# Inputs ahead of weights, modulation rows in four column groups, and w_k taken part by part

### Which function is being tuned?

```python
# modulation: six rows of 1024 for c; the first two also for the context vector c_ctx
sh1x, sc1x, g1x, sh2x, sc2x, g2x = split(silu(c) @ w_ada + b_ada, 6)
sh1c, sc1c, ...                  = split(silu(c_ctx) @ w_ada + b_ada, 6)
hc = rms_norm(ctx, norm1_g) * (1 + sc1c) + sh1c      # 256 context positions x 1024
hx = rms_norm(x,   norm1_g) * (1 + sc1x) + sh1x      # 256 positions x 1024
k, v, lr = (hx or hc) @ w_in[...]                    # 512, 1024 and 32 columns, for both
u, vs, q, r, ga, gb = hx @ w_in[...]                 # q: 512 columns, the others 1024
log_decay = log_sigmoid(lr @ w2 + b2) / 16           # "logits", two directions x 4 heads
o = chunked gated linear attention(q, k, v, log_decay), both directions
x = x + g1x * mixer(...); later: x = x + g2x * conv_ffn(rms_norm(x, norm2_g) * (1 + sc2x) + sh2x)
```

### Which lines change?

The context and x are loaded ahead of the modulation weights, and w_k and the rank weights between the parts of the modulation weights. The eight products of one modulation part go to four 32-column groups of the array and leave four partial sums on partitions 0, 32, 64 and 96; the product that turns them to feature order (`two_rows`) also adds them. The mean squares are summed by TensorE (eight products for each of two inputs) and no longer by VectorE. w_k and the rank projection run k by k, each k as soon as its activations and its weight part are there, and the modulation parts 1 to 3 stand between them. w_k, w_q and all of w_v go through the slots by blocks of features. The logits move from beside w_v to the second half of w_q. Of the 16 steps of the later rows, VectorE takes 6 ahead of the decays (15 before), 5 ahead of the scores and 5 behind the normed vs; their second operand moves from PSUM to SBUF.

```diff
 
         adab = [at(f"adab{i}", [P, KD, 4 * P], arena + o_) for i, o_ in enumerate((69632, 36864))]
-        modrow = at("modrow", [2, 2, 4 * P], arena + 4096)
-
-        ADA_RING = [5, 6, 0, 1, 2, 3, 4, 5, 6, 0, 1, 4, 0, 1, 4, 1]
+        modrow = at("modrow", [P, 2, 4 * P], arena + 4096)
+        r_both = at("r_both", [P, 2 * N1], arena)
+        silu_c = [at("silu_c0", [P, 4 * P], area_r), at("silu_c1", [P, 4 * P], arena + 86016)]
+
+        IN_S, IN_VX, IN_VC, IN_H, IN_KD, IN_KS = range(6)
+        ADA_RING = [IN_S, IN_VX, IN_VC, IN_S, IN_VX, IN_VC, IN_H, IN_S, IN_H, IN_S, IN_H,
+                    IN_KD, IN_KS, IN_KD, IN_KS, IN_KD]
...
@@ -535,22 +543,32 @@
             small(c2[:], a["c2"], first_in)
             small(ident[:], a["ident"], first_in)
 
+            def group_block(g, j):
+
+                u, ks_ = SLOTS * g, slice(2 * j, 2 * j + 2)
+                if g:
+                    sp.wait_ge(block_lo, 8 * (g - 1) + 2 * j + 2)
+                sp.dma_start(w_raw[:, :, ks_], a["s0"][u:u + SLOTS, :, ks_].rearrange("o p k m -> p o k m")) \
+                    .then_inc(landed[j], 16)
+
+            n_pv = PV["norm1_g"] + KD
+            small(averages[:, 0], a["averages"][:, 0], ctx_in)
+            small(ctxt[:], a["ctx"], ctx_in)
+            small(pv[:, 0:n_pv], a["pv"][:, 0:n_pv], x_in)
+            small(x[:], a["x"], x_in)
             for j in range(4):
                 if j >= 2:
                     sp.wait_ge(ada_done, j - 1)
                 for half in range(2):
                     ks_ = slice(4 * half, 4 * half + 4)
                     sp.dma_start(adab[j % 2][:, ks_], a["w_ada_first"][j][:, ks_]).then_inc(ada_in[j % 2][half], 16)
-                    if j == 1 and half == 0:
-                        small(ctxt[:], a["ctx"], ctx_in)
+                    if half == 0:
+                        group_block(0, j)
                 if j == 0:
-                    small(averages[:], a["averages"], ctx_in)
-                    small(pv[:], a["pv"], ctx_in)
-                elif j == 1:
-                    small(x[:], a["x"], x_in)
-            for s in range(SLOTS):
-                stream_unit("s0", s, s)
-            small(wlr[:], a["w_lr"], small_in)
+                    small(wlr[:], a["w_lr"], wlr_in)
+                elif j == 2:
+                    small(averages[:, 1:], a["averages"][:, 1:], small_in)
+                    small(pv[:, n_pv:], a["pv"][:, n_pv:], pv_rest_in)
             small(csil[:], a["c"].partition_broadcast(P), small_in)
             small(gla_masks[:], a["gla_masks"], small_in)
 
@@ -597,53 +615,55 @@
                             sp.wait_ge(lo_ready, u - 3)
                             stream_unit(name, u, u % SLOTS)
 
-                    def group_blocks(g):
-
-
-                        u = GROUP0 + SLOTS * g
-                        for j in range(4):
-                            ks_ = slice(2 * j, 2 * j + 2)
-                            sp.wait_ge(block_lo, 8 * (g - 1) + 2 * j + 2)
-                            sp.dma_start(w_raw[:, :, ks_], a[name][u:u + SLOTS, :, ks_].rearrange("o p k m -> p o k m")) \
-                                .then_inc(landed[j], 16)
-
-                    sp.wait_ge(std_ready, 2)
-                    sp.wait_ge(ada_done, 3)
+                    for j in range(3):
+                        group_block(1, j)
+                    sp.wait_ge(ms_ready, 1)
                     ada_rows(0)
-                    ada_rows(1)
-                    slot_units(4, 5)
-                    ada_rows(2)
-                    slot_units(5, 6)
-                    ada_rows(3)
-                    slot_units(6, 7)
-                    ada_rows(4)
-                    slot_units(7, 8)
-                    ada_rows(5)
-                    sp.wait_ge(ada_done, 4)
-                    ada_rows(6)
+                    group_block(1, 3)
                     sp.wait_ge(cleared, 1)
                     for i in range(3):
                         for d in range(2):
                             r0 = 2 * RANK * i + RANK * d
                             small(w2[r0:r0 + RANK, d], a["gla_w2"][d], w2_in)
+                    sp.wait_ge(split_ready, 8 * S_X + KD)
+                    ada_rows(1)
+                    ada_rows(2)
+                    for j in range(4):
+                        group_block(2, j)
+                        if j < 3:
+                            ada_rows(3 + j)
+                    sp.wait_ge(z_done, 2 * HG)
+                    ada_rows(6)
+                    group_block(3, 0)
                     ada_rows(7)
-                    slot_units(8, 10)
-                    ada_rows(8)
-                    slot_units(10, 12)
-                    for p in range(9, 12):
-                        ada_rows(p)
-                    slot_units(12, 16)
-                    for p in range(12, 16):
-                        ada_rows(p)
+                    for j in range(1, 4):
+                        group_block(3, j)
+                    for j in range(4):
+                        group_block(4, j)
+                    sp.wait_ge(csil_ready, 3)
                     small(sguw[:], a["sgu_w"], stage_in)
-                    for g in range(1, GROUPS):
-                        group_blocks(g)
+                    for j in range(4):
+                        if j < 3:
+                            ada_rows(8 + j)
+                        group_block(5, j)
+                    for j in range(4):
+                        group_block(6, j)
                     slot_units(28, 32)
                     sp.wait_ge(kd_ready, 2)
                     small(rows[:, 0], a["sgu_ln_g"].partition_broadcast(P), stage_in)
                     small(rows[:, 1], a["sgu_ln_b"].partition_broadcast(P), stage_in)
                     small(rows[:, 2], a["sgu_b"].partition_broadcast(P), stage_in)
-                    first = 8
+                    sp.wait_ge(sc_done, 4)
+                    sp.wait_ge(kt_done, 8)
+                    ada_rows(11)
+                    ada_rows(12)
+                    slot_units(32, 36)
+                    ada_rows(13)
+                    slot_units(36, 38)
+                    ada_rows(14)
+                    slot_units(38, 40)
+                    ada_rows(15)
+                    first = 10
                 pieces = [(first, n // 4, 0)]
                 if "a_in" in parts:
 
...
             pe.wait_ge(warm, 1)
-            for _ in range(16):
+            for _ in range(8):
                 mm(banks[0][:, 0:P], part_sum[:, 0:P], part_sum[:, 0:P], start=True, stop=True)
             pe.wait_ge(first_in, 32)
             pe.wait_ge(csil_ready, 1)
 
-            def mod_rows(j, behind=None, beside=None):
-
-                if j >= 2:
-                    pe.wait_ge(modrow_ready, j - 1)
+            def mean_square(i):
+
+                for k in range(KD):
+                    pe.wait_ge(sq_ready, 8 * i + k + 1)
+                    ins = mm(banks[(4, 0)[i]][:, 0:N1], over_d, (sq, sqx)[i][:, k, 0:N1], start=(k == 0), stop=(k == KD - 1))
+                ins.then_inc(ms_ready, 1)
+
+            def mod_rows(j):
+
+
+                if j:
+                    pe.wait_ge(modrow_ready, j)
                 for k in range(KD):
                     if k % 4 == 0:
                         pe.wait_ge(ada_in[j % 2][k // 4], 16 * (j // 2) + 16)
-                    ins = mm(banks[6 + j % 2][0:2, :], c2[:, k], adab[j % 2][:, k], start=(k == 0), stop=(k == KD - 1))
-                    if k == behind:
-                        beside()
+                    g = 32 * (k % 4)
+                    ins = mm(banks[7][g:g + 2, :], c2[:, k], adab[j % 2][:, k], start=(k < 4), stop=(k >= 4))
                 ins.then_inc(ada_done, 1)
 
             def flip_rows(j):
 
                 pe.wait_ge(modrow_ready, j + 1)
-                if j >= 2:
-                    pe.wait_ge(mod_taken, j - 1)
+                if j:
+                    pe.wait_ge(gain_ready, j)
                 for i in range(4):
-                    ins = nc.tensor.transpose(banks[2 + j % 2][:, 2 * i:2 * i + 2],
-                                              modrow[:, j % 2, i * P:(i + 1) * P], ident[0:2, 0:2])
+                    ins = mm(banks[5][:, 8 * j + 2 * i:8 * j + 2 * i + 2], modrow[:, j % 2, i * P:(i + 1) * P], two_rows[:],
+                             start=True, stop=True)
                 ins.then_inc(mod_flipped, 1)
 
-            def mean_square(i):
-
-                pe.wait_ge(ctx_in, 48)
-                if i == RMS_X:
-                    pe.wait_ge(std_ready, 1)
-                for n, k in enumerate((0, 6, 7)):
-                    if n < 2:
-                        pe.wait_ge(*((sum_ready, i + 1) if n == 0 else (sq_ready, 8 * i + 8)))
-                    ins = mm(banks[4][:, i * N1:(i + 1) * N1], over_d, (sq, sqx)[i][:, k, 0:N1], start=(n == 0), stop=(n == 2))
-                ins.then_inc(ms_ready, 1)
-
-            def tile_blocks(s, k0, k1_):
-
-
-                for k in range(k0, k1_):
```

(252 more changed lines are left out.)

64 lines of the change are left out of this document (22 added, 42 removed).

### Where does the old version spend its time?

How to read it: one execution, slowest core, us unless ns; L and a number is a source line. 1 busy time by engine, 2 the same in 40 slices (tenths; PEclk the granted TensorE clock), 3 DMA queues, 4 the chain that set the end, 5 groups by cost and what they waited for, 6 DMA issues and landing times.

```text
span 1243.2 us, 26081 instructions
## 1 busy us (share of the span) xinstructions
PE 1223.5 (98%) x9026; PEld 1127.9 (91%) x9026; DVE 736.0 (59%) x1718; ACT 722.2 (58%) x1325; POOL 880.3 (71%) x387
## 2 busy tenths in 40 slices
PE   9999999999999999999999999999999999999997
PEld 3678899988998888889999999999999999999986
DVE  3989972244587774159884375555634757555633
ACT  3656654565666665479642366666655547666753
POOL 0357857568869888957533248888898868888795
PEclk9999999999999999999998999999999999999999
DMA  9995355446646665645332126555566555656562
GB/s 369 408 366 186 102 187 153 119 149 205 183 142 210 190 186 164 188 146 162 118 98 75 52 88 190 182 183 172 159 187 196 174 166 170 193 180 185 154 200 71
DMA packets 66038, 217.76 MB, mean 175 GB/s; under 512 B 9904, under 2 KB 17328, under 8 KB 62624
## 3 DMA queue, kind: packets, MB, share of 16 engines
q1 hardware_dynamic: 65952, 216.59, 55.0%
HBM read 215.52 MB, written 1.05 MB: 174 GB/s over the span
## 4 chain that ended last, share of the span: by engine, by line
issue 38%; POOL 37%; PE 22%; ACT 1%; POOLq 1%; DVE 1%; ACTq 0%; DVEq 0%
POOL w_lo L673 36%; PE bank L802 10%; PE bank L1135 5%; PE bank L894 3%; PE bank L903 1%; PE bank L898 1%; POOL w_lo L680 1%; POOLq L670 0%; ACT h L1689 0%; ACT w_hi L1689 0%; POOLq L672 0%; PE bank L948 0%; PE bank L724 0%; PE bank L729 0%; PE bank L725 0%
## 5 line engine op out<-in xcount | busy, mean ns | idle before, releaser
L673 POOL TENSOR_TENSOR w_lo<-w_raw,w_hi 128x1024 fp32r<-128x1024 f32 x340 | 812.8, 2404 | 325.1 <-ACT w_hi L1689 323.7
L1689 ACT ACTIVATE w_hi<-w_raw 128x1024 fp32r<-128x1024 f32 (+1 forms) x372 | 378.1, 1020 | 103.0 <-PE bank L903 34.8
L802 PE MATMUL bank<-a_hi,w_hi 128*128 128x264 f32 (+3 forms) x704 | 200.5, 285 | 0.6 <-DVE a_lo L3670 0.6
L802 PE MATMUL bank<-a_hi,w_lo 128*128 128x264 f32 (+3 forms) x704 | 200.2, 284 | 0.0
L802 PE MATMUL bank<-a_lo,w_hi 128*128 128x264 f32 (+3 forms) x704 | 199.9, 284 | 0.0
L802 PEld LDWEIGHTS bank<-a_hi,w_hi 128*128 128x128 f32 x704 | 132.9, 189 | 0.8 <-DVE a_lo L3670 0.8
L802 PEld LDWEIGHTS bank<-a_lo,w_hi 128*128 128x128 f32 x704 | 132.9, 189 | 0.1
L802 PEld LDWEIGHTS bank<-a_hi,w_lo 128*128 128x128 f32 x704 | 132.9, 189 | 0.0
L3745 DVE SCALAR_TENSOR_TENSOR bank<-row_mean,cols,bank 128x260 f32<-128x260 f32 (+3 forms) x112 | 54.6, 488 | 115.8 <-ACT cols L1689 113.0
L763 PE MATMUL bank<-a_parts,w_hi 128*128 128x256 f32 x448 | 81.5, 284 | 0.5 <-DVE a_parts L2952 0.4
L894 PE MATMUL bank<-g_parts,w_hi 128*128 128x512 f32 x308 | 78.9, 396 | 0.0
(11 more groups left out here) (548 smaller groups left out, 2933.1 us busy)
## 6 DMA issues: line engine op xcount, KB each, us to landing
w_raw<-in_s SPq DMA_DIRECT2D x284, 512.0 KB, 3.6
w_raw<-in_down SPq DMA_DIRECT2D x48, 512.0 KB, 3.5
adaw<-in_w_ada SPq DMA_DIRECT2D x16, 1024.0 KB, 9.7
w_raw<-in_down SPq DMA_DIRECT2D x24, 384.0 KB, 3.3
adab<-in_w_ada_first SPq DMA_DIRECT2D x8, 1024.0 KB, 8.7
ctxt<-in_ctx SPq DMA_DIRECT2D x1, 1024.0 KB, 11.3
x<-in_x SPq DMA_DIRECT2D x1, 1024.0 KB, 15.3
out_h<-h SPq DMA_DIRECT2D x4, 256.0 KB, 2.6
```

The lines of the kernel that those rows point to most:

```text
L673: pool.tensor_tensor(w_lo[:, s], w_raw[:, s], w_hi[:, s].bitcast(F32), ALU.subtract) \
L802: ins = mm(banks[bank][:, tk], w_[:, s, k], x_[:, k, tk], start=(m == 0), stop=(m == 3 * KD - 1))
L1689: return nc.scalar.activation(out_, in_, f, **kw)
```

### What were the times without the change?

| what | value |
|---|---|
| time of three runs | 1243.83, 1244.7, 1246.42 us |
| profiled execution, span | 1243.2 us |
| TensorE (PE) busy | 1223.5 us, 98% |
| weight loads (PEld) busy | 1127.9 us, 91% |
| GpSimd (POOL) busy | 880.3 us, 71% |
| VectorE (DVE) busy | 736.0 us, 59% |
| ScalarE (ACT) busy | 722.2 us, 58% |
| DMA, 20 to 60 us | 397 to 422 GB/s |
| VectorE busy, 110 to 120 us | 9.93 of 10 us |

### Did it help?

The edit cost 1.4% of the run time.

The kernel after takes 1262.6 us (median of four runs, 1261.2 to 1264.55) against 1244.8 us before. The ratio is 1.0144, with a 95% interval of 1.0132 to 1.0156: it is 17.8 us slower. The profiled execution has a span of 1259.4 us; before it was 1243.2 us.

A forecast was written before the change was run, and what follows sets the result against it. TensorE, busy for 98% of the span, was taken to bound the kernel. w_v starting at about 73.5 us instead of 81.5 moves everything behind it 8 us earlier, for 1237 us, range 1231 to 1243 us.

The forecast's parts named there:

- the way to slower: Later modulation steps: SBUF operand may contend with GpSimd, some 40 us more of VectorE, kernel about 1252 us; chance of slower 0.07.
- The later steps move behind the decays and leave VectorE earlier for the scores: On VectorE: with later modulation steps behind the decays it is free earlier for the scores; no size given.
- The shift of w_v's start lasts to the end: On TensorE: w_v starts 8 us earlier, and everything behind it moves by the same amount to the end.
- The modulation in column groups: On TensorE: eight overlapping products take 2.1 us per modulation part in place of 7.03, about 20 us less in all.
- The start: TensorE up to w_v: first k of w_k at about 21.5 us, w_k ends at about 58, w_v starts at about 73.5.

### Why was the prediction wrong?

**The outcome and its main cause.** I forecast 1237 us, faster by 8; it was 1262.6 us, slower by 17.8. The main cause is the one detail I had named as the way to slower: the second operand of the later modulation steps moved from PSUM to SBUF. Each of these 16 steps is four products of 128x512 on VectorE (pieces). A piece takes 0.68 us with its operand in PSUM, and in SBUF 1.78 us beside GpSimd's small blocks and 2.88 us beside its 128x1024 remainders. In the kernel after, the 64 pieces average 1.253 us and hold VectorE for 76.4 us. The same move made alone in the kernel before cost 26.6 us (1271.2 against 1244.6). In the kernel after, the operand put back in PSUM for 8 of the 16 steps gave back 6.4 us (1256.2), although that edit adds a wait of 2.8 us. With the products of all steps left out, the kernel after took 1241.2 us, 21.4 us less, while the kernel before did not change measurably (1244.1 against 1244.6). So VectorE's steps make the whole loss, and the operand is shown for a part of it in the kernel after and as enough by itself in the kernel before. In my sum this hazard stood at nothing. As a rival I had priced it at 40 us more of VectorE, near the 36 us that the averages give (64 times 1.253 less 0.683 us), but at 1252 us for the kernel, 11 us too low. The chance of 0.07 for slower was far too low for a hazard that the trace showed at work: in the kernel before, one product on the vs tile took 1.23 us at one time and 3.34 us at another, with the same shape.

The Trainium skill, page "SBUF — State Buffer", section "Who interferes with whom", says that a VectorE instruction with two SBUF inputs contends with a GpSimd instruction that reads SBUF, and calls the ports that the two engines share an exclusive lock. The traces agree: in the kernel before with the operand in SBUF, VectorE finished one piece per GpSimd remainder, every 2.8 us, and eight remainders took 22.35 us in place of 20.25.

**The later steps move behind the decays and leave VectorE earlier for the scores.** This step failed. Six steps stand ahead of the decays and not 15, but the decays start at 104.3 us, and before at 103.9 us. Steps 1 and 2 now stand between the rank projection and the first use of the logits, and TensorE waits 3.6 us there and 0.8 us for a rank operand ahead of them. These two steps ran at full speed (0.69 us a piece). Step 0 ahead of them did not: three of its pieces took 1.77 us beside GpSimd, 3.3 us too long in all, and VectorE had no gap behind it that could take this up. So an estimate from these rows puts some 3.3 of the 4.4 us to the operand and the rest to the new places; no run separates them. The next three steps (12 pieces) took 14.5 us, and 7.3 us with their operand in PSUM. With the operand of steps 3 to 10 back in PSUM the decays started at 96.4 us, the wait of 7.6 us ahead of the second half of w_v fell to 1.1 us, the scores came 9.4 us earlier and the kernel took 1256.2 us.

**The shift of w_v's start lasts to the end.** This step failed too. The reasoning held only as long as TensorE was what bound. In the kernel after it waits 7.6 us at w_v and goes on at half clock for a while. Moving ScalarE's evictions ahead of its powers removed that wait and gave back at most 1 us (1261.6): TensorE then waited 3.3 us for GpSimd and 6.2 us at the keys. VectorE's chain bound this stretch, not the order on ScalarE.

**The modulation in column groups.** Right: I took 2.1 us for a part, and it is 1.90 us for 7.03 before, 3.7 times as fast. The Trainium skill, page "TensorE: Matmul & The Clock Gate", section "Why this matters for your kernels", gives 2.38 times for three tiles of 32 rows by 512 columns in separate column groups; the trace shows more with four groups.

**The start.** Mis-sized: I put the first k of w_k at 21.5 us, the end of w_k with the rank at 58 (its terms add up to 58.5 us before any wait) and the start of w_v at 73.5 us. They were 26.8, 66.7 and 87.2 us. The sum had nothing for the mean squares that TensorE now adds up ahead of the first modulation part: they hold it from 8.4 to 17.8 us, and ScalarE, with three of the eight squares of x done, waits 2.9 us for the sum of the context. The root of x, its reciprocal and the scaling come so late that TensorE stands still for 5.1 us ahead of the first k, and that k then ran at the low clock (granted 0.50, the 1.2 GHz level, from 28 to 30 us; 5.1 us up to the next modulation part, where the third k took 3.7 us). At 66.7 us the kernel is only about 1 us ahead of the kernel before (62.6 us and 5 us of rank products). The kernel before spends the 20 us that the change saves on modulation while inputs arrive anyway; the new order stands still for inputs, turned rows and clock in much of that time. Without the steps' products the new start and the rest gain 3.4 us on the kernel before, and 2.9 us on the kernel before without them (1241.2 against 1244.1), less than half of the 8 I forecast; only 0.6 us of that is visible at the scores (136.98 against 137.62 us).

**What stays open.** How the 21.4 us split between slow pieces and their new places was tried only for steps 3 to 10; the kernel after was never run with the operand of all 16 steps in PSUM, so the share of the new places is not known. Steps 0 to 2 and 11 to 15 were not moved back by themselves. The 0.6 us by which the kernel without products leads at the scores is 3.1 us at the end of the profiled executions (spans of 1240.1 and 1243.2 us); what makes the difference behind the scores is open.

### What carries over to other kernels?

When a buffer moves from PSUM to SBUF, look up every VectorE instruction that reads it: here one that had two SBUF operands ran at the pace of GpSimd's instructions, and slowed GpSimd in turn. Price such an instruction by the slow rows of its kind in the trace, not by its own time before. And when work is taken off the front of the bounding engine, follow the engines behind it: the gain lasts only if their chains come earlier as well.

### What did the runs show that was not expected?

- A piece of 512 columns waited for whole GpSimd instructions: 0.68, 1.78 or 2.88 us, by what GpSimd ran beside it. On VectorE's way to the first k, beside GpSimd's first remainders, a step of 8 columns took 1.23 us, where one of 4 columns took 0.17, and the scaling of 128x512 context values 2.25 us, where the same instruction took 0.62 us later; it may be the same wait, but that was not tested.
- The operand's place alone cost 26.6 us in the old order, more than all the products together in the new one (21.4 us). In the old order ten steps stand ahead of the last rank operand, and VectorE started it at 98.05 us instead of 80.68.
- TensorE waited 7.6 us at w_v, and the granted clock of the 10 us from 110 us on was 0.60 on average; from this wait to the scores it took some 2 us longer than with a wait of 1.1 us.
- The wait moved when it was attacked at one engine: without the 7.6 us wait, 3.3 and 6.2 us stood elsewhere, and the time changed by at most 1 us.
